# The first expert of a routed mixture is gathered and multiplied before the last two token tiles are routed

**Profile.** One profiled execution on the slowest core, in us unless ns is written; L12 is line 12 of the kernel. 1 busy time (PEld: TensorE's weight loads), 2 busy tenths in 40 slices (PEclk: granted clock), 3 DMA queues, 4 the chain that ended last, 5 costly groups with the idle time before them and its releaser, 6 DMA issues.

```text
span 1852.6 us, 28640 instructions
## 1 busy us (share of the span) xinstructions
PE 1812.1 (98%) x10382; PEld 1457.7 (79%) x10382; DVE 827.0 (45%) x1777; ACT 293.0 (16%) x733; POOL 562.7 (30%) x644
## 2 busy tenths in 40 slices
PE   8999999999999999999999699999999999999997
PEld 7889668898488896688984578888888888888875
DVE  5656755476652766554764852322222122112221
ACT  1022110221211221102211111111111111111111
POOL 5933212043030331120420123333333333433332
PEclk9999999999999999999999699999999999999998
DMA  7641622324422316223131689887888888988883
GB/s 274 229 177 69 252 92 90 128 69 164 175 92 91 126 69 261 88 84 136 68 126 69 226 282 338 332 338 293 335 330 319 319 331 316 340 320 327 327 289 154
DMA packets 80703, 391.10 MB, mean 211 GB/s; under 512 B 16750, under 2 KB 17030, under 8 KB 47792
## 3 DMA queue, kind: packets, MB, share of 16 engines
q1 hardware_dynamic: 50240, 310.42, 44.9%
q0 software_dynamic: 24960, 57.79, 8.5%
q10 hardware_dynamic: 5360, 21.03, 2.8%
HBM read 354.99 MB, written 60.40 MB: 224 GB/s over the span
## 4 chain that ended last, share of the span: by engine, by line
PE 91%; DVE 3%; POOL 3%; issue 2%; DMA 1%; ACT 0%; POOLq 0%; DVEq 0%; SPq 0%; ACTq 0%
PE ps_proj L653 24%; PE ps_proj L997 7%; PE ps_proj L999 6%; PE ps_proj L682 6%; PE ps_state L1018 6%; PE ps_num L1018 6%; PE ps_proj L694 5%; PE ps_rows L999 3%; PE ps_rows L997 3%; PE ps_scores L999 3%; PE ps_scores L997 3%; PE ps_scores L682 3%; PE ps_proj L715 2%; PE ps_num L1025 2%; PE ps_state L682 1%
## 5 line engine op out<-in xcount | busy, mean ns | idle before, releaser
L997 PE MATMUL ps_proj<-hnT,wo 128*128 128x128 f32 (+3 forms) x1024 | 209.2, 286 | 0.5 <-ACT hnT L1206 0.5
L999 PE MATMUL ps_proj<-hnT,wo 128*128 128x128 f32 (+3 forms) x1024 | 206.9, 284 | 0.0
L997 PEld LDWEIGHTS ps_proj<-hnT,wo 128*128 128x128 f32 x1024 | 160.5, 192 | 14.6 <-issue 13.6
L999 PEld LDWEIGHTS ps_proj<-hnT,wo 128*128 128x128 f32 x1024 | 159.8, 192 | 0.0
L653 PE MATMUL ps_proj<-hnT,ww 128*128 128x256 f32 x640 | 151.6, 380 | 0.0
L653 PEld LDWEIGHTS ps_proj<-hnT,ww 128*128 128x128 f32 x640 | 119.4, 190 | 16.6 <-issue 1.4
L1344 POOL TENSOR_TENSOR xres<-ww 128x512 f32<-128x512 f32 x12 | 15.2, 1268 | 297.7 <-DMA ww<-in_w_slots 280.1
L997 PE MATMUL ps_rows<-hnT,wo 128*128 128x128 f32 (+3 forms) x512 | 103.5, 284 | 0.0
L999 PE MATMUL ps_scores<-hnT,wo 128*128 128x128 f32 (+3 forms) x512 | 103.5, 284 | 0.0
L997 PE MATMUL ps_scores<-hnT,wo 128*128 128x128 f32 (+3 forms) x512 | 103.5, 284 | 0.0
L999 PE MATMUL ps_rows<-hnT,wo 128*128 128x128 f32 (+3 forms) x512 | 103.5, 284 | 0.0
(11 more groups left out here) (463 smaller groups left out, 3528.0 us busy)
## 6 DMA issues: line engine op xcount, KB each, us to landing
wo<-in_w_gu SPq DMA_DIRECT2D x128, 1024.0 KB
ww<-in_w_slots SPq DMA_DIRECT2D x43, 1024.0 KB, 4.9
og<-in_w_dn SPq DMA_DIRECT2D x32, 1024.0 KB
vx<-in_w_dn SPq DMA_DIRECT2D x32, 1024.0 KB
xin<-in_x SPq DMA_DIRECT2D x16, 512.0 KB, 6.2
ww<-w_v_sums SPq DMA_DIRECT2D x16, 512.0 KB, 3.5
xres<-in_x SPq DMA_DIRECT2D x16, 512.0 KB, 6.3
x_rows<-x ACTq DMA_DIRECT2D x16, 512.0 KB, 3.3
```

The lines of the kernel that those rows point to most:

```text
L997: pe.matmul(GU[m][:, 0:n_], wo[:, kt, m * P:(m + 1) * P], xT[:, kt, 0:n_], start=(kt == 0), stop=(kt == KT - 1), skip_group_check=True)
L999: mm = pe.matmul(GU[m][:, CAP:CAP + n_], wo[:, kt, FF + m * P:FF + (m + 1) * P], xT[:, kt, 0:n_], start=False, stop=(kt == KT - 1), skip_g ...
```

**Old kernel.**

| | us |
|---|---|
| median of three runs (lowest to highest) | 1853.14 (1851.97 to 1853.81) |
| the profiled execution's own time | 1854.28 |
| its span | 1852.6 |
| TensorE busy in the span | 1812.1 (98%) |
| VectorE busy | 827.0 (45%) |
| GpSimd busy | 562.7 (30%) |
| mean DMA throughput | 211 GB/s |

**Task.**

```python
x = x + jnp.concatenate([y_m, y_c], axis=-1) @ w_out
hn2 = rms_norm(x, norm_ffn)
...
g_sel = jnp.argmax(group_logits, axis=-1)
in_group = jnp.take_along_axis(exp_logits, g_sel[:, None, None], axis=1)[:, 0]
top_val, top_idx = lax.top_k(in_group, TOP_K)
top_w = jax.nn.softmax(top_val, axis=-1) * p_g[:, None]
expert_id = g_sel[:, None] * EXPERTS_PER_GROUP + top_idx
...
a = x_blk @ w_gate[e]
u = x_blk @ w_up[e]
return (jax.nn.silu(a) * u) @ w_down[e]
...
return jnp.zeros((n_tok, d), h.dtype).at[buf_tok].add(buf_w[:, None] * yb)
...
x = x + moe
return rms_norm(x, norm_final)
```

**Modification.** The table of tiles 0 to 13 is turned into expert 0's 128 main rows as soon as it is made (`items_made` 1), ahead of the routing of tiles 14 and 15. If expert 0 has fewer than 128 tokens by then, `fill` raises the count, so that its tokens of the last two tiles get slots of the tail. TensorE transposes the main rows, adds the ranks of the last two tiles, multiplies the main rows by gate and up (128 columns), and puts the second half of the table between the third and the fourth of eight parts of that product. Expert 0's tail goes through gate and up in products of its own, four column groups beside each other, and is turned back before the tail's down products. The weights of expert 0 are loaded as the output projection frees their buffers, not behind the last logits. The second expert's number and main rows are found before the rest is sorted. The store of tile 14's normed rows moves behind tile 15's logits on ScalarE, and VectorE's bookkeeping (`visits`) moves behind the first expert's sums, with the second expert's hidden product within it. The core of the diff:

```diff
+            def gate_up_piece(e, j):
+                sp.dma_start(wgu[j], w_gu[bass.ds(e, 1), j].rearrange("o p n -> p (o n)")).then_inc(
+                    S_(f"wgu_loaded{j}"), 16)
+            def first_weights():
+                sp.wait_ge(S_("yn_ready"), NTILE)
+                down_piece(0, 0)
+                sp.wait_ge(S_("out_part_done"), out_part_end(NB - 1, 1, 7))
+                gate_up_piece(0, 0)
+                gate_up_piece(0, 1)
+                sp.wait_ge(S_("out_part_done"), out_part_end(NB - 1, 1, 3))
+                gate_up_piece(0, 2)
+                gate_up_piece(0, 3)
+                sp.wait_ge(S_("out_part_done"), out_part_end(NB - 1, 1, 4))
+                down_piece(0, 1)
...
+            sp.wait_ge(S_("items_made"), ITEMS["second"])
+            e = sp.value_load(expert_second[0:1, 0:1], min_val=0, max_val=NE - 1)
+            expert_weights(e, 1)
...
             def half_ranks(i):
 
                 pe.wait_ge(S_("mask_ready"), NB + i)
+                if i == 0:
+                    pe.matmul(RB[:, TL * NE:TL * NE + 1], ones[:], before[:, TL, 0:1], start=True, stop=True)
                 pe.matmul(RB[:, 0:TL * NE], upper[:], picks[:, 384:384 + TL * NE], start=True, stop=False)
+                if i == 1:
+                    pe.wait_ge(S_("logits_emptied"), NTILE)
+                    pe.matmul(STA[:, 0, 0:NE], ones[:], before[:, CT, :], start=True, stop=True)
...
             router_logits(NTILE - 2, CT - 2)
             router_turn(NB - 1, CT - 1)
             router_rows(NTILE - 2)
-            router_logits(NTILE - 1, CT - 1)
-            router_rows(NTILE - 1)
-
             pe.wait_ge(S_("table_added"), NB)
             pe.matmul(SC[:, 0:2 * NE], tab[:, 0:P], ident[0:2 * NE, 0:2 * NE], start=True, stop=False,
                       skip_group_check=True)
             pe.matmul(SC[:, 2 * NE:4 * NE], tab4[:], ident[0:2 * NE, 0:2 * NE], start=False, stop=False,
                       skip_group_check=True)
+            router_logits(NTILE - 1, CT - 1)
             half_table(0)
-            half_ranks(1)
-            pe.wait_ge(S_("logits_emptied"), NTILE)
-            pe.matmul(STA[:, 0, 0:NE], ones[:], before[:, CT, :], start=True, stop=True)
-            half_table(1).then_inc(S_("table_turned"), 1)
+            router_rows(NTILE - 1)
...
+            def first_gate_up():
+
+                def gate_and_up(kt, m):
+                    at = m % 2 * 2 * P
+                    pe.matmul(PROJ[:, m // 2, at:at + P], wo[:, kt, m * P:(m + 1) * P], xT[:, kt, 0:P],
+                              start=(kt == 0 and m % 2 == 0), stop=(kt == KT - 1), skip_group_check=True)
+                    return pe.matmul(PROJ[:, m // 2, at + P:at + 2 * P], wo[:, kt, FF + m * P:FF + (m + 1) * P],
+                                     xT[:, kt, 0:P], start=False, stop=(kt == KT - 1), skip_group_check=True)
+
+                pe.wait_ge(S_("xT_ready"), 2)
+                pe.wait_ge(S_("out_read"), NB * NOR)
+                for kt in range(KT - 2):
+                    if kt % 2 == 0:
+                        pe.wait_ge(S_(f"wgu_loaded{kt // 2}"), 16)
+                    if kt == FIRST_TABLE:
+                        half_table(1)
+                    for m in range(FT):
+                        gate_and_up(kt, m)
+                pe.wait_ge(S_("items_made"), ITEMS["weights"])
+                tail_transposes(0)
+                pe.wait_ge(S_(f"wgu_loaded{NWS - 1}"), 16)
+                for half in range(2):
+                    for kt in (KT - 2, KT - 1):
+                        for m in (2 * half, 2 * half + 1):
+                            mm = gate_and_up(kt, m)
+                    mm.then_inc(S_("half_done"), 1)
+
+            def late_gate_up():
+
+                pe.wait_ge(S_("xT_ready"), 3)
+                for kt in range(KT):
+                    both = wo[:, kt, :].rearrange("p (a n) -> p a n", a=2)
+                    for j in range(TQ):
+                        mm = pe.matmul(SC[j * R1:(j + 1) * R1, 0:2 * P].rearrange("p (a n) -> p a n", a=2),
+                                       xT[:, kt, P:CAP], both[:, :, j * P:(j + 1) * P],
+                                       start=(kt == 0), stop=(kt == KT - 1), tile_position=(0, j * R1))
+                    if kt % 2 == 1:
+                        mm.then_inc(S_("wgu_used"), 1)
...
-            pe.wait_ge(S_("items_made"), ITEMS["weights"])
-            x_transposes(0, 0)
-            for k in range(NE):
+            def down(k, turned):
+
+                down_main(k, turned)
+                if kind(k) != "S":
+                    down_tail()
+
+            pe.wait_ge(S_("hn2T_ready"), 2 * NTILE)
+            main_transposes(0)
+            half_ranks(1)
+            first_gate_up()
+            late_gate_up()
+            x_transposes(1, 0)
+            down_main(0, 2)
+            pe.wait_ge(S_("hid_ready"), 3)
+            pe.transpose(RB[:, 0:P], late_hidden, ident[:]).then_inc(S_("late_turned"), 1)
+            pe.wait_ge(S_("late_hid_ready"), 1)
+            down_tail()
+            for k in range(1, NE):
...
             pool.wait_ge(S_("items_made"), ITEMS["main_rows"])
-            gather(0, 0, 0, "items")
+            gather_main(idx[:, 0:1])
+            for i in range(2):
+                pool.wait_ge(S_(f"hn2_stored{i}"), 16 * NTILE // 2)
+                pool.wait_ge(S_(f"x2_stored{i}"), 16 * NTILE // 2)
+            pool.wait_ge(S_("items_made"), ITEMS["items"])
+            gather_tail(0)
+            pool.wait_ge(S_("items_made"), ITEMS["second"])
+            pool.wait_ge(S_("xT_done"), 2)
+            own_instruction(pool)
+            gather_main(idx_second[:, 0:1])
             rows_in(0, 0)
             pool.wait_ge(S_("items_made"), ITEMS["sorted"])
-            gather(1, rank_of[1], 1)
...
                 out_reads(1, ("c21",))
+                with dve.If(b > NB - 2):
+                    early.rows_token()
+                    early.weights()
+                    early.rows_weight()
+                    early.place()
+                    early.one_hot()
+                    own_instruction(dve)
                 normed_rows(2)
                 with dve.If(b > NB - 2):
-                    early.weights()
-                    early.rows_token()
-                    early.rows_weight()
                     logits(NTILE - 2, CT - 2)
-                    early.place()
-                    early.one_hot()
-                    dve.wait_ge(S_("table_added"), NB - 1)
-                    dve.tensor_copy(tab4[:].rearrange("n (j i) -> n j i", j=TQ),
-                                    tab[:, P:CAP].unsqueeze(1).broadcast_to([2 * NE, TQ, R1])
-                                    ).then_inc(S_("table_added"), 1)
+                    then(dve.tensor_scalar(fill[:], RB[:, TL * NE:TL * NE + 1], -1.0 / P, 1.0, ALU.mult, ALU.add))
+                    then(dve.scalar_tensor_tensor(out=before[:, TL, 0:1], in0=fill[:], scalar=0.0, in1=before[:, TL, 0:1],
+                                                  op0=ALU.max, op1=ALU.add))
+                    dve.wait_ge(S_("table_turned"), TABLES["early"])
+                    then(dve.tensor_copy(main_c[:, 0:1], SC[:, 0:1]))
+                    decoded(main_r[:, 0:1], main_c[:, 0:1], 1, pad[:, 0:1], other[:, 0:1])
+                    then(dve.tensor_copy(idx[:, 0:1], main_r[:, 0:1]))
+                    dve.sem_inc(S_("items_made"), 1)
                     own_instruction(dve)
                 normed_rows(3)
...
+            def second_item():
+                r = rank_of[1]
+                row = prod3[:, NE - 1]
+                hot_ = prod3[:, NE - 2]
+                then(dve.tensor_scalar(hot_, rank_e, float(r), None, ALU.is_equal))
+                then(dve.tensor_tensor(row, hot_, eidx[:], ALU.mult))
+                then(dve.tensor_reduce(expert_r[:, 0:1], row, AX.X, ALU.add))
+                then(dve.tensor_copy(expert_second[:], expert_r[:, 0:1]))
+                then(dve.tensor_tensor(row, hot_, main_e, ALU.mult))
+                then(dve.tensor_reduce(main_c[:, 0:1], row, AX.X, ALU.add))
+                decoded(main_r[:, 0:1], main_c[:, 0:1], 1, pad[:, 0:1], other[:, 0:1])
+                then(dve.tensor_copy(idx_second[:], main_r[:, 0:1]))
+                dve.sem_inc(S_("items_made"), 1)
+
+            by_r = [P, NE, NE]
+            then(dve.tensor_copy(total[:], STA[:, 0, 0:NE]))
+            then(dve.scalar_tensor_tensor(out=key, in0=total[:], scalar=64.0, in1=kept_first[:], op0=ALU.mult,
+                                          op1=ALU.subtract))
+            then(dve.tensor_tensor(perm3, key.unsqueeze(1).broadcast_to(by_r), key.unsqueeze(2).broadcast_to(by_r),
+                                   ALU.is_gt))
+            then(dve.tensor_reduce(rank_e.unsqueeze(2), perm3, AX.X, ALU.add))
+            dve.wait_ge(S_("table_turned"), TABLES["whole"])
...
+            second_item()
...
+            first_hidden()
             by_rank(main_e, NE, main_c)
```

(132 more changed lines are left out.)

87 lines of the change are left out of this document (43 added, 44 removed).

**Effect.** About level: a run takes 0.46% more time than it did.

The changed kernel takes 1861.50 us (median of five runs, 1860.77 to 1862.10), the kernel before 1852.29 us beside it; the ratio is 1.0046 (95% interval 1.0034 to 1.0057), so it is 0.46% slower. The profiled execution took 1860.77 us.

What follows compares the result with a forecast made beforehand. It took the routing of the last two tiles and the first gather, not TensorE, as the bound: 10.7 us won, about 5.5 us added, 5 us left, so 1848.0 us, 8 times in 10 between 1842.5 and 1853.0.

Steps and rivals of the forecast that it cites:

- The first gather moves ahead of the last routing: Between first half table and first gather: routing of the last two tiles, about 10 us (1031.79 to 1041.76), is taken out.
- 10.7 us are won: At the first gather's transposes: they start at about 1042 instead of 1052.75 us, 10.7 us earlier.
- 5.5 us are added behind it: First expert's span (32.5 us): ranks, second half table, late rows' products and tail wait, less narrower main products, add about 5.5 us.
- about 5 us remain at the second expert: At the second expert's gate and up, before at 1085.27 us: about 5 us of gain is left, giving 1848.0 us.
- The clock behaves nearly as before: TensorE's clock falls and rises again nearly as before, since TensorE still waits for the earlier gather; no time assigned.
- The experts behind it are bound by TensorE and keep the gain: Experts after the first: TensorE bounds them, so the 5 us gain stays to the end.
- The strongest way to the other side: First three experts: VectorE's bookkeeping ends 8 us later, TensorE waits 3 us in each, 1857 us; slower by over 0.2%: 0.09.

**Why the prediction was wrong.**

The main cause. The change is 0.46% slower (1861.5 against 1852.3 us) because the first expert's scatter waits for the visit indices (the row numbers that VectorE's bookkeeping makes), which VectorE finishes 8 us later (1098.5 instead of 1090.6 us), while TensorE is 6 us ahead. Behind that scatter stand, in GpSimd's order, the gathers for the second and fourth experts, and behind those, in VectorE's order, the third expert's hidden product (activated gate times up, which its down products read). With the scatter by plain row indices, so that it no longer waits, and the first expert's last norm and the second expert's hidden product ahead of the bookkeeping, the kernel took 1852.5 us: 9.0 of the 9.2 us came back, and beside the kernel before the ratio was 0.9993.

Point by point:

- *The first gather moves ahead of the last routing, 10.7 us are won, 5.5 us are added behind it, and about 5 us remain at the second expert.* The sum was right, in part by luck: the second expert's gate and up started at 1079.32 instead of 1085.27 us, 5.9 us earlier, but both terms were off. The first transposes came 7.2 us earlier, not 10.7: the first half table was multiplied 2.0 us later (1033.21 instead of 1031.19 us; the whole stage ran 1.2 us later, and TensorE waited 3.4 us for tile 14's logits), and the gather took 5.91 us instead of 4.49. And the span from there grew by 1.3 us, not 5.5: the second half table ran at full clock (1.90 us), the tail's gather landed without a wait, and the low clock ended sooner.
- *The clock behaves nearly as before.* It did not. In the first expert 1.2 GHz ended about 4 us after the first transposes (at about 1049 us), before the change about 8 us after them (at about 1061 us). Behind the first expert, where it had stayed at full speed, it fell: after the 4.68 us wait the granted clock was 0.59, then 0.50 and 0.54, which is 1.2 GHz, until about 1134 us; that cost 3.9 us.
- *The experts behind it are bound by TensorE and keep the gain.* This is the step that failed. TensorE was 98% busy before, but the lists of VectorE and GpSimd that feed it there had only a margin. To the third expert's hidden product VectorE was free 3.2 us early before the change; after it, VectorE came to it at 1128.50, 4.8 us after TensorE was ready for it. The fourth expert's rows were requested at 1105.66 before the change and read at 1124.30, when the third expert's gate and up were through. After it, they were requested at 1111.55 and TensorE was ready at 1116.66: of some 18 us of margin 5 were left, and the gather took 9.7. TensorE waited 4.68 and 5.34 us there, 10.0 us together, which with the clock is more than the 5.9 us won.
- *The strongest way to the other side: late bookkeeping on VectorE, three waits of 3 us, 1857 us; slower had a chance of 0.09.* This mechanism is the one that came, but the size came out differently: not three even waits, but two in one stretch, 10.0 us together, and the clock on top. What was missed is that the delays meet. VectorE does its work in order, so the third expert's product also stood behind 5.1 us of overflow bookkeeping, which before the change was done 3.2 us ahead of that product. With that bookkeeping one expert later the kernel took 1856.7 us.
- *Contention was not in the sum.* The weight loads go out when TensorE has used a buffer, so a faster TensorE moved them from behind the gathers to in front of them. With the fourth expert's loads held back the residual gather took 4.4 us instead of 7.3, and the kernel 1858.3 us. The Trainium skill, page "DMA: Bandwidth & Descriptors", section "Issuing engines are not separate DMA queues", says that transfers started by the sync and gpsimd engines run on the same 16 DMA engines and interleave. This trace agrees: the row gather landed in 9.7 us beside the loads and in 5.6 us with them held.
- *The copy that the change adds was overlooked.* One MB in the first block, beside a store on the path, cost 1.5 us of TensorE's time near 110 us (wait 2.3 instead of 0.8 us with the copy moved to the last block; 0.7 us in the kernel before). Moved alone it gave 0.4 us, or 1.2 us measured from the kernel before beside it, which is within what the runs vary; whether the later chain hid the rest is not shown.

The parts are not a sum. With the three edits together (scatter by plain indices, later overflow bookkeeping, copy moved) the kernel took 1845.9 us, 7.3 us below the kernel before, though the copy alone gave nothing that stands clear of the noise.

**What to carry to other kernels.**

When an engine that is 98% busy is to arrive earlier, list for the next two or three stages when each of its inputs is requested and when it is used; the smallest margin, less what the same edit delays on the other engines, is what the change can keep. Work that was moved off the path goes to the end of an in-order list, and everything behind it in that list moves as well: look for the next request on that engine, not only for the work itself. The first large wait in the list need not be the one to remove; the fourth expert's gather, named for 4.7 us, gave nothing when it was issued 12.7 us earlier, because another input came later still.

**What the runs showed of the hardware that was not expected.**

- A gather of 128 rows of 4 KB landed in 4.4 us with the next weight loads held back, and in 7.3, 9.5 and 9.8 us beside four weight loads of 1 MB, of which the first had been issued 4 to 5 us ahead of it.
- After a wait of 4.68 us TensorE's granted clock fell from 1.00 to 0.50, and it stayed there through the next wait; after waits of 1.59 us (kernel before) and 2.67 us (scatter by plain indices) it stayed at 1.00.
- The first expert, of the same instructions, ended between 2.9 and 5.9 us earlier than before the change in five profiled executions with the copy in the first block, with the low clock lasting until about 1049 us in the changed kernel and about 1054 us with the scatter by plain indices.
